# Gate pieces behind the second context tile, shift products reordered, key copies alone in their steps

### Which function is being tuned?

```python
sh_x, sc_x, gt_x = ada_modulation(c[:, None, :], w_mod[l], b_mod[l])      # scale, shift, gate
sh_c, sc_c, gt_c = ada_modulation(c_ctx[None, None, :], w_mod[l], b_mod[l])
hx = rms_norm(x, norm_g[l]) * (1.0 + sc_x) + sh_x
hc = rms_norm(ctx, norm_g[l]) * (1.0 + sc_c) + sh_c
kv_c = hc @ w_in[l][:, RET_QK:2 * RET_QK + RET_V]
s_f, s_b = context_states(kc_h, vc_h, lg_f, lg_b)                         # start states of both scans
px = split_columns(hx @ w_in[l])              # q, k, v, z_a, u, v_g, z_b, g_a, g_b
qh, kh = axial_rope(qh), axial_rope(kh)
ret_f = retention_scan(qh, kh, vh, lg_f, state_f, True)
ret_b = retention_scan(reversed qh, kh, vh, lg_b, state_b, False)[reversed]
y_a = head_group_norm(ret_f + ret_b, ret_norm_g) * silu(z_a)
y_b = chunk_spatial_gating(u, v_g, ...) * silu(z_b)
merged = sigmoid(g_a) * (y_a @ w_proj_a) + sigmoid(g_b) * (y_b @ w_proj_b)
x = x + gt_x * (merged @ w_out)
return rms_norm(x, final_norm_g)
```

### What was edited?

- Opening part, loads: GpSimd issues the gate pieces `wm` 8 to 11 only when the second context tile (17) has landed; the rotary adds of k of block 0 stand before them in its list.
- Opening part, TensorE: the transposes of tiles 8 to 11 stand together ahead of the product of piece 6; the last z product and one half of k of block 2 stand ahead of the product of piece 7. VectorE and ScalarE have their work on tiles 8 to 11 reordered to match, and ScalarE's sum of squares of tile 17 stands one place earlier.
- The gate products 10 and 11 leave the place before the context products, and stand in the backward sweep of head 0 behind its first fill; all gate products write to bank 4 in place of bank 3, and VectorE's sum of the gate stands between the scaled key copies (`kS`) and the start states.
- Backward sweep of head 0: fills 6 and 7 have banks 4 and 5 of their own, so that fill 6 no longer waits for the rotary products of q of block 3. A step in which VectorE makes a key copy has no rotary product; those of q of block 3 stand in chunks 10 to 7, and the last key copy in chunk 6. The rotary products of q of block 1 stay ahead of the sweep.
- GpSimd also waits for the transposed keys of block 3 before it issues the weights of head 1.

```diff
         return t if t < 8 else (3, 6, 2, 3)[t - 8]
+    def z0_bank(n):
+        return n % 4 if n < 6 else n - 2
+
     def zraw_bank(n):
...
         elif 5 <= j < 8:
             pe.wait_ge(ab_done.sem, ab_done["shift", j - 1])
-        out = ps[7 if j < 8 else 3][:, 4 * j:4 * j + 4]
+        elif j == 8:
+            pe.wait_ge(v_out.sem, v_out[0, 3, 0])
+        out = ps[7 if j < 8 else 4][:, 4 * j:4 * j + 4]
         for half in range(2):
...
                                         for kt in range(8)]).then_inc(z_mm.sem, 1)
-    def pe_k2(pe):
-
-        pe.wait_ge(xn_done.sem, xn_done[11])
-        for half in range(2):
-            last = group(pe, ps[2 + half][:], [(wkq[:, 1, kt, half * 128:(half + 1) * 128], hxT[:, kt, 1024:1536])
-                                               for kt in range(8)])
-        last.then_inc(qk_mm.sem, 1)
+    def pe_k2(pe, half):
+
+        if half == 0:
+            pe.wait_ge(xn_done.sem, xn_done[11])
+        last = group(pe, ps[2 + half][:], [(wkq[:, 1, kt, half * 128:(half + 1) * 128], hxT[:, kt, 1024:1536])
+                                           for kt in range(8)])
+        if half == 1:
+            last.then_inc(qk_mm.sem, 1)
...
             if i == 0:
                 if b == 0:
-                    pe.wait_ge(z_out.sem, z_out[n - 1, 4 + bank])
+                    if n == 1 and s == "q":
+                        pe.wait_ge(rope_mul.sem, rope_mul[0, 3, "q", 1])
+                    else:
+                        pe.wait_ge(z_out.sem, z_out[n - 1, 4 + bank])
                     if half == 0:
...
             pe_hx(pe, 4, 0)
             pe_hx(pe, 4, 1)
-        else:
-            pe.wait_ge(ab_done.sem, ab_done["gate"])
         group(pe, ps[2 + j][:, 0:256], [(hcT[:, kt, tok], wh[:, 1, kt, :]) for kt in range(8)])
...
                 pe.wait_ge(rope_mul.sem, rope_mul[0, 2, "q", 1])
             elif n == 6:
-                pe.wait_ge(rope_mul.sem, rope_mul[0, 3, "q", 1])
+                pe.wait_ge(ab_done.sem, ab_done["gate"])
+            elif n == 7:
+                pe.wait_ge(v_out.sem, v_out[0, 3, 1])
         if n < 4:
...
             w, half, b = 3, n // 2 - 2, 2 + n % 2
         for kt in range(4 * i, 4 * i + 4):
-            last = pe.matmul(ps[n % 4][:], wh[:, w, kt, half * 128:(half + 1) * 128], hxT[:, kt, b * 512:(b + 1) * 512],
+            last = pe.matmul(ps[z0_bank(n)][:], wh[:, w, kt, half * 128:(half + 1) * 128],
+                             hxT[:, kt, b * 512:(b + 1) * 512],
                              start=(kt == 0), stop=(kt == 7))
...
         fill(pe, h, 0, 0)
         fill(pe, h, 0, 1)
+        if h == 0:
+            pe_mod(pe, 10)
+            pe_mod(pe, 11)
         pe_s0(pe, h, 1)
...
         elif h > 0:
             pe.wait_ge(yn_done.sem, yn_done[h - 1, NT - 2 + c])
+        else:
+            pe.wait_ge(z_out.sem, z_out[0, 6 + c])
         pe.wait_ge(pt_done.sem, pt_done[h, b])
...
         pe_zraw(pe, 2)
         pe_mod(pe, 5)
-        pe_xtk(pe, 8)
-        pe_xtk(pe, 9)
+        for t in range(8, 12):
+            pe_xtk(pe, t)
         pe_mod(pe, 6)
-        pe_xtk(pe, 10)
-        pe_xtk(pe, 11)
         pe_zraw(pe, 3)
+        pe_k2(pe, 0)
         pe_mod(pe, 7)
-        pe_k2(pe)
+        pe_k2(pe, 1)
         pe_bias(pe)
...
         for t in range(16, 18):
             pe_xtr(pe, t)
+        pe_v0(pe, 3, [1])
         pe_mod(pe, 8)
         pe_mod(pe, 9)
-        pe_v0(pe, 3, [1])
-        pe_mod(pe, 10)
-        pe_mod(pe, 11)
         pe_ctx0(pe, 0)
...
             dt, tb = zn // 2 - 2, 2 + zn % 2
             act.wait_ge(z_mm.sem, z_mm[0, zn])
-            act.activation(out=yaT[:, dt, tb * 512:(tb + 1) * 512], in_=ps[zn % 4][:],
+            act.activation(out=yaT[:, dt, tb * 512:(tb + 1) * 512], in_=ps[z0_bank(zn)][:],
                            func=AF.Silu).then_inc(z_out.sem, 1)
...
         act_rope(act, 3)
         act_sq(act, 8)
+        act_raw_q(act, 0, 0)
+        act_raw_q(act, 0, 1)
         act_sq(act, 9)
         act_root(act, 8)
-        act_raw_q(act, 0, 0)
-        act_raw_q(act, 0, 1)
-        act_sq(act, 10)
         act_raw_q(act, 1, 0)
         act_raw_q(act, 1, 1)
+        act_sq(act, 10)
+        act_raw_z(act, 0)
         act_sq(act, 11)
         act_root(act, 10)
-        act_raw_z(act, 0)
         act_raw_z(act, 1)
...
         act_sq(act, 16)
         act_v(act, 0, 2, 0)
+        act_sq(act, 17)
         act_v(act, 0, 2, 1)
         act_hx(act, 3, 0)
         act_hx(act, 3, 1)
-        act_sq(act, 17)
         act_root(act, 16)
...
         dve.wait_ge(mod_mm.sem, mod_mm[11])
-        dve.tensor_tensor(out=gcol[:], in0=ps[3][:, 32:48].rearrange("p (a b) -> p a b", a=8)[:, :, 0],
+        dve.tensor_tensor(out=gcol[:], in0=ps[4][:, 32:48].rearrange("p (a b) -> p a b", a=8)[:, :, 0],
                           in1=colv[:, 16:24], op=ALU.add).then_inc(ab_done.sem, 1)
...
         dve_scale(dve, 3)
         dve_wz(dve)
-        for t in range(8, 12):
-            dve_xb(dve, t)
+        dve_xb(dve, 8)
+        dve_xb(dve, 9)
         dve_shift(dve, 4)
         dve_rows(dve, 0)
+        dve_xb(dve, 10)
+        dve_xb(dve, 11)
         dve_shift(dve, 5)
         dve_rows(dve, 2)
-        dve_xn(dve, 8)
-        dve_xn(dve, 9)
+        for t in range(8, 12):
+            dve_xn(dve, t)
         dve_shift(dve, 6)
         dve_rows(dve, 4)
-        dve_xn(dve, 10)
-        dve_xn(dve, 11)
         dve_shift(dve, 7)
...
         dve_hx(dve, 4, 0)
         dve_rope(dve, 0, 0, "q")
-        dve_gate_col(dve)
         dve_rope(dve, 0, 1, "q")
...
         if h > 0:
             dve_ya(dve, h - 1, 2)
+        else:
+            dve_gate_col(dve)
         dve_s0(dve, h, 1)
...
         for c in range(NT - 1, 0, -1):
             dve_sb(dve, h, c)
-            if c in (11, 7):
-                dve_kb(dve, h, (c - 7) // 4)
-            if h == 0 and c >= 8:
-                f, half = divmod((15 - c) % 4, 2)
-                dve_rope_part(dve, 0, 2 if c >= 12 else 3, "q", f, half)
+            if c in ((11, 6) if h == 0 else (11, 7)):
+                dve_kb(dve, h, 1 if c == 11 else 0)
+            elif h == 0 and c >= 7:
+                b = 2 if c >= 12 else 3
+                f, half = divmod((15 if b == 2 else 10) - c, 2)
+                dve_rope_part(dve, 0, b, "q", f, half)
...
             pool.wait_ge(hxd_done.sem, hxd_done[0, 6])
             pool.wait_ge(hxa_done.sem, hxa_done[0, 7])
+            pool.wait_ge(d_xs[3].sem, d_xs[3][17])
         pool.dma_start(out=wm[j][:], in_=wm_d[j]).then_inc(d_wm[j].sem, 16)
...
             pool_wm(pool, j)
         pool_wh(pool, 0, 2)
+        pool_rope(pool, 0, 0, "k")
         for j in range(8, 12):
             pool_wm(pool, j)
-        for b in blocks:
+        for b in range(1, 4):
             pool_rope(pool, 0, b, "k")
...
         if h == 0:
             pool.wait_ge(ctx_mm.sem, ctx_mm[0, 1])
+            pool.wait_ge(d_kn[3].sem, d_kn[3][0])
             pool_wh(pool, 1, 1)
```

### Where does the old version spend its time?

The page is one execution under the profiler, slowest core; times in us unless marked ns, Lnnn a source line. Parts: engine busy times, 40 slices in busy tenths (PEclk is TensorE's granted clock), DMA queues, the critical chain, the costliest instruction groups (busy, mean ns, idle before and its releaser), DMA issues.

```text
span 824.3 us, 14929 instructions; the slowest of 8 cores (821.0 to 824.3 us)
## 1 busy us (share of the span) xinstructions
PE 778.4 (94%) x4605; PEld 427.9 (52%) x4688; DVE 455.3 (55%) x783; ACT 415.0 (50%) x887; POOL 326.6 (40%) x415
## 2 busy tenths in 40 slices
PE   2688889999999999999999999999999999999996
PEld 2346546775666566655544445544444444444443
DVE  3356797787877779754524669941111111111676
ACT  6965567668767775886636653221111111111444
POOL 3014355752773477156623366624243412211000
PEclk9999899999999999999999999999999999999999
DMA  8999752327214512860157042001344223310696
GB/s 228 170 202 235 92 77 41 52 30 102 45 33 67 83 34 40 128 103 15 27 101 177 5 66 38 1 26 41 89 78 92 72 42 52 52 51 1 185 300 230
DMA packets 50077, 72.14 MB, mean 88 GB/s; under 512 B 36560, under 2 KB 36688, under 8 KB 48592
## 3 DMA queue, kind: packets, MB, share of 16 engines
q0 software_dynamic: 5760, 29.62, 23.9%
q1 hardware_dynamic: 44096, 41.29, 19.7%
q10 hardware_dynamic: 144, 0.26, 0.1%
HBM read 84.00 MB, written 8.40 MB: 112 GB/s over the span
## 4 chain that ended last, share of the span: by engine, by line
PE 84%; DMA 9%; DVE 3%; issue 2%; SPq 1%; ACT 1%; POOL 1%; DVEq 0%; ACTq 0%; POOLq 0%
PE ps L374 58%; PE ps L583 10%; PE ps L745 7%; PE ps L627 5%; DMA sb_wm<-wm 4%; DMA sb_xs<-ctx 2%; DMA sb_xs<-x 2%; PE ps L713 2%; PE ps L644 1%; PE ps L848 1%; DVE sb_rtmp L1391 1%; SPq L1874 1%; PE ps L518 1%; DVE sb_rtmp L1394 0%; PE ps L664 0%
## 5 line engine op out<-in xcount | busy, mean ns | idle before, releaser
L1650 DVE TENSOR_TENSOR sb_sga<-ps,sb_sga 128x512 f32<-128x512 f32 x32 | 22.1, 692 | 179.4 <-ACT sb_sgb L1244 179.4
L374 PE MATMUL ps<-sb_hxT,sb_w4s 128*128 128x512 bf16 x502 | 115.0, 379 | 0.5
L1243 ACT ACTIVATE sb_sga<-ps 128x512 f32<-128x512 f32 x32 | 19.1, 597 | 179.2 <-PE ps L374 179.2
L1856 POOL TENSOR_TENSOR sb_mT<-sb_sga,sb_sgb 128x512 bf16<-128x512 f32 x32 | 40.5, 1264 | 159.5 <-DVE sb_sgb L1651 159.5
L583 PE MATMUL ps<-sb_hxT,sb_wh 128*128 128x512 bf16 x360 | 86.5, 379 | 0.6
L374 PEld LDWEIGHTS ps<-sb_hxT,sb_w4s 128*128 128x128 bf16 x512 | 50.0, 98 | 60.2
L1716 POOL TENSOR_TENSOR sb_qfb<-sb_q,sb_qdec 128x256 bf16<-128x256 bf16 x64 | 43.0, 672 | 66.1 <-DVE sb_kS L1438 45.2
L1394 DVE TENSOR_TENSOR sb_rtmp<-ps,sb_rope 128x512 f32<-128x512 f32 x108 | 68.5, 684 | 0.8 <-POOL sb_k L1702 0.7
L374 PE MATMUL ps<-sb_wh,sb_hxT 128*128 128x256 bf16 x512 | 60.3, 273 | 0.6
L1702 POOL TENSOR_TENSOR sb_k<-sb_rtmp 128x512 bf16<-128x512 f32 x32 | 40.5, 1282 | 50.7 <-DVE sb_rtmp L1394 48.6
L374 PE MATMUL ps<-sb_yaT,sb_w4s 128*128 128x512 bf16 x251 | 59.9, 379 | 0.3
(11 more groups left out here) (189 smaller groups left out, 1442.2 us busy)
## 6 DMA issues: line engine op xcount, KB each, us to landing
sb_xs<-x SPq DMA_DIRECT2D x32, 512.0 KB, 7.4
sb_wh<-wh POOLq DMA_DIRECT2D x16, 512.0 KB, 9.9
sb_w4s<-w POOLq DMA_DIRECT2D x8, 1024.0 KB, 9.9
y<-sb_xs SPq DMA_DIRECT2D x15, 512.0 KB, 4.7
sb_wm<-wm POOLq DMA_DIRECT2D x12, 512.0 KB, 15.2
sb_wst<-wout SPq DMA_DIRECT2D x8, 512.0 KB, 8.0
sb_wU<-wB POOLq DMA_DIRECT2D x1, 2048.0 KB, 16.4
sb_wV<-wB POOLq DMA_DIRECT2D x1, 2048.0 KB, 16.0
```

The costliest lines, as they stand in the source:

```text
L374: last = pe.matmul(out, l, r, start=(i == 0), stop=(i == len(pairs) - 1))
L1650: dve.tensor_tensor(out=sga[n % 2][:], in0=ps[base + 2][:], in1=sga[n % 2][:], op=ALU.mult)
L1856: pool.tensor_tensor(out=mT[:, dtile, tb * 512:(tb + 1) * 512], in0=sga[n % 2][:], in1=sgb[n % 2][:], op=ALU.add).then_inc(m_done.sem, 1)
```

### How fast was the old version?

| | before |
|---|---|
| median of 3 runs | 827.58 us (826.38 to 827.66) |
| profiled execution | 825.4 us |
| its span, slowest core (core 2) | 824.3 us |
| spans of the 8 cores | 821.0 to 824.3 us |
| busy: TensorE (PE) | 778.4 us, 94% |
| busy: VectorE (DVE) | 455.3 us, 55% |
| busy: ScalarE (ACT) | 415.0 us, 50% |
| busy: GpSimd (POOL) | 326.6 us, 40% |
| PE busy and granted clock, 70 to 80 us | 9.99 of 10 us, 1.00 |
| the same, 80 to 90 us | 5.32 of 10 us, 0.68 |
| the same, 90 to 100 us | 9.46 of 10 us, 0.98 |
| the same, 100 to 110 us | 8.86 of 10 us, 1.00 |
| the same, 110 to 120 us | 7.19 of 10 us, 1.00 |
| the same, 120 to 130 us | 9.95 of 10 us, 1.00 |

### What happened to the run time?

The kernel needs nearly the same time, 0.3% more.

The changed kernel took 830.24 us, the kernel before 826.75 us in the same session (medians of 7 runs each). The ratio is 1.003, with a 95% interval of 1.0018 to 1.0043: slower by 0.3%. The ratio leaves out runs in which the cores of one die ran at a lower granted clock than the others; two of the changed kernel, 850.74 and 852.97 us, were such, and the median of its other five is 829.50 us.

The account below looks back on a forecast made before the run. The prediction took TensorE to be short of tiles where the change acts and full from 130 us on. Its terms, 3.0 + 1.6 + 0.7 + 1.0 + 0.2 = 6.5 us, gave 821.1 us, range 818.8 to 825.4 us.

Parts of the forecast that it names:

- the sum: Gain before 130 us, carried to the end: 3.0 + 1.6 + 0.7 + 1.0 + 0.2 = 6.5 us.
- the slower case: GpSimd's adds of k of block 1 behind its wait for tile 17: landing at 82 us gives about 830 us; slower, chance 0.04.
- Nothing is added: Whole change: it adds no work, gate products only move; no cost term in the forecast.
- the 73 to 77 us that I estimated: Opening loads: time at which the last context tile lands with the gate pieces held back.
- The waiting that was to be won back: TensorE before block 3's transposes and inside its k: some 3 us of 4.6 us waiting goes, plus 1.6 us slow clock.
- the tiles would land sooner: Opening loads: context tiles, 18.6 us from issue to landing, come earlier once the gate pieces stop sharing the queues.
- The order of the shift products: Opening, TensorE: new order fills a wait for piece 7, but tiles behind it arrive no earlier; 0.2 us.
- The stretch from k of block 3 to the sweep: Rotary products start earlier and carry the gain on; it grows 0.7 us as VectorE has the context tiles done beforehand.
- The sweep: Of two rotary waits, 2.8 us, the first stays, the second, 1.5 us, goes; 1.0 us counted because of VectorE's pace.
- The end moves by the sum: From 130 us on TensorE is full, so the kernel's end moves by the summed gain, 6.5 us.

### Why was the prediction wrong?

I forecast 821.1 us and a gain of 6.5 us; the kernel became 0.3% slower, 830.24 us against 826.75 us. The main cause is that the change puts GpSimd's rotary adds of k of block 1 behind a wait for context tile 17. VectorE then has none of its three product buffers free, the tiles of block 3, whose scaling stands behind those products, are late, and TensorE stands still 5.3 to 8.0 us before their transposes, on every core. With the adds of blocks 1 and 2 moved in front of that wait, and nothing else, the kernel took 821.61 us against 827.68 us of the kernel before in the same session; with the wait deleted 823.02 us; with only the wait and the move of the adds of block 0 put into the kernel before 831.71 us.

Point by point:

- The step that failed: the sum had no term for the adds behind the wait. I had seen this road and used it for the slower case, but said that it would bite only if the tile landed as late as 82 us, and that "Nothing is added". In the runs it bit at all eight landings, from 74.8 to 80.7 us. On core 6 of the changed kernel tile 17 landed at 74.8 us, within the 73 to 77 us that I estimated, and TensorE still stood 7.1 us. That core's GpSimd timeline:

```profile
67.44 2.59 POOL L1717 TENSOR_TENSOR sb_k<-sb_rtmp 128x512 bf16<-128x512 f32 x2 [19.08 <-DVE sb_rtmp L1403]
75.33 2.17 POOL L1707 DMA_DIRECT2D sb_wm<-wm  x4 [5.30 <-DMA sb_xs<-ctx]
77.52 4.92 POOL L1717 TENSOR_TENSOR sb_k<-sb_rtmp 128x512 bf16<-128x512 f32 x4
```

- From the landing to the first transpose it takes 8.3 us on each of the eight cores of the changed kernel, as on the slowest, 3 (80.7 to 89.05 us), and on core 6 (74.8 to 83.14 us): issue of the gate pieces, one add, two products, the scaling. TensorE's work in the meantime, v of blocks 0 to 2, ends 10.6 us after its start, at 81.0 and 76.1 us. Both the landing and that start follow the arrival of the last shift piece, so an early core is early in both and idles no less. I had compared a landing on an absolute clock with a schedule that moves along with it, and had not added up what follows the landing. On the page of before v ended at 79.0 us; my own 73 to 77 us and these 8.3 us put the transposes at 81.3 to 85.3 us, which is 2.3 to 6.3 us of idle time, an estimate from both kernels' rows.
- The waiting that was to be won back, 4.6 us and 1.6 us of slow clock, was mostly that of one core. I read it from the page of the slowest core, 2; the other seven had no wait before the transposes and 0.7 to 2.3 us inside k of block 3. From the start of v to k of block 3 they took 13.7 to 13.9 us, and with the adds of blocks 1 and 2 moved in front of the wait the median core takes 13.7 us too. So the 2.5 us before the transposes were worth nothing on the other seven.
- That the tiles would land sooner was right: the two context tiles took 8.5 to 10.5 us from issue (median of the two, by core) in place of 13.3 to 20.2 us. But six of the eight cores had tile 17 later than the 73 to 77 us that I estimated. And with the wait deleted they still took only 9.0 to 12.9 us: there the gate pieces were issued 4.7 us after the start of v, with the adds of block 0 ahead of them, in place of 1.9 to 2.1 us before it. Most of the gain did not need the wait.
- The order of the shift products: I allowed 0.2 us. v starts at 71.6 and 70.6 us (medians) with the old order, at 70.0, 69.5 and 68.7 us with the new. The cores of one profile spread over 3.8 to 6.9 us here, and no run changed this part alone, so its size stays open. Two distances that do not hang on the spread say that 0.2 us was too little: from the product of piece 7 to the start of v it is 5.1 to 5.3 us with the old order and 3.3 to 3.5 us with the new, on every core; and TensorE's wait for ScalarE's copies of the raw products, 0.2 to 4.2 us with the old order, is 0.2 to 0.5 us with the new.
- The stretch from k of block 3 to the sweep: I allowed 0.7 us for VectorE's earlier context tiles. It is 1.4 us shorter at the median (20.4 to 19.0 us). In the kernel before seven cores stood 1.4 to 1.8 us for the gate's sum ahead of the second context product, and this wait is gone, while the wait for the start states rose from 0.8 to 1.5 us. That is the gate, and it acts on nearly every core. The late tiles were felt on three: where ScalarE's work on block 3, behind its own wait for tile 17, held up k of block 3 (0.7 to 1.6 us on cores 2, 6 and 7), the stretch took 21.5 to 22.4 us, and 19.7 to 20.8 us on the others; with only the loads' part put into the kernel before it took 20.0 to 20.2 us on all eight.
- The sweep: 1.0 us forecast, 1.06 us measured (19.24 to 18.18 us), on each core alike. One rotary wait went, the other stayed, and VectorE's pace left 0.5 us at the end, as forecast.
- The end moves by the sum: right, the part after the first scores took 697.7 to 697.8 us in all five kernels, by the medians of their cores.

### What carries over to other kernels?

A wait put in front of a transfer holds up everything behind it in that engine's list; before adding one, list what stands behind it and how many buffers its consumers can run ahead. Compare two times by what both depend on, not on the clock of one profile: here the landing of the tile and the end of TensorE's work moved together, so TensorE stood on early and on late cores alike. And when the time is that of the slowest of eight cores, ask whether the wait on the page is on the others too, before it is counted as to be won.

### What did the runs show of the hardware?

The first scaling of a tile of block 3 took 2.77 us on all eight cores of the changed kernel, and the others of the same shape 0.74 us; it began while GpSimd's adds were running back to back (four in 4.92 us). This is VectorE's timeline of core 3, just that instruction:

```profile
86.14 2.77 DVE L1293 TENSOR_SCALAR sb_xb<-sb_xs,sb_rstd 128x1024 bf16<-128x1024 f32 x1
```

The adds had 2.2 us left to run when it began. In the kernel before (core 2) and with the adds of blocks 1 and 2 ahead of the gate pieces (core 7) the longest was 1.76 us, with 1.8 to 1.9 us of adds left. So the first scaling, beside the adds set free late, took 2.0 us longer than an undisturbed one (2.77 - 0.74) on the path to the first transpose, and 1.0 us longer than in the kernel before (2.77 - 1.76); that is part of the 8.3 us above. The Trainium skill, page "SBUF — State Buffer", section "Who interferes with whom", has VectorE and GpSimd share one pair of ports, says that `tensor_scalar` can be in a mode that needs it, and that the second of the two to issue "fully blocks". By that rule the trace agrees in kind, though 2.77 us is longer than any one add (1.23 us on average): it is the instruction that starts during the adds that is long, and only that one. That the ports are the reason was not tested apart.

TensorE's clock fell during the long pause. On core 3 of the changed kernel it had stood since 81.0 us; from 80 to 85 us the granted clock was 1.00 (2.4 GHz), from 86 to 92 us 0.50, the lower of its two levels (1.2 GHz), and then 1.00 again. The 32 transposes, begun at 89.05 us, took 3.3 to 3.6 us over the eight cores, against 2.5 to 2.6 us on the cores of the kernel before that came to them without a pause. So up to 1 us of the loss is this.
